# A two-layer transformer block in one kernel: the idle TensorE products between the layers and in the last chain left out

**Profiler page.** How to read it: one execution, slowest core, us unless ns; L and a number is a source line. 1 busy time by engine, 2 the same in 40 slices (tenths; PEclk the granted TensorE clock), 3 DMA queues, 4 the chain that set the end, 5 groups by cost and what they waited for, 6 DMA issues and landing times.

```text
span 1832.0 us, 25541 instructions
## 1 busy us (share of the span) xinstructions
PE 1815.3 (99%) x9070; PEld 1511.2 (82%) x9070; DVE 1046.5 (57%) x1767; ACT 665.0 (36%) x1279; POOL 36.0 (2%) x58
## 2 busy tenths in 40 slices
PE   9999999999999999999999999999999999999998
PEld 7788888888888888878878887888888888888887
DVE  7643434444433788853348865666667666765334
ACT  6533332322223454442226343434433333443222
POOL 0000000000000000000002000000000000000001
PEclk9999999999999999999999999999999999999999
DMA  6322222222232433233338363211212222224332
GB/s 233 121 79 92 80 80 92 80 92 81 80 103 81 137 105 120 95 102 105 100 96 222 108 223 127 79 48 58 80 46 80 82 69 80 69 69 136 117 114 104
DMA packets 54166, 186.16 MB, mean 102 GB/s; under 512 B 6689, under 2 KB 7585, under 8 KB 53601
## 3 DMA queue, kind: packets, MB, share of 16 engines
q1 hardware_dynamic: 49536, 170.78, 27.9%
q0 software_dynamic: 4576, 14.68, 2.9%
HBM read 177.05 MB, written 8.39 MB: 101 GB/s over the span
## 4 chain that ended last, share of the span: by engine, by line
PE 92%; DVE 4%; DVEq 1%; ACT 1%; issue 1%; DMA 0%; SPq 0%; ACTq 0%
PE strip L423 24%; PE strip L425 23%; PE strip L424 23%; PE scores L423 2%; PE scores L424 2%; PE scores L425 2%; PE outputs L425 2%; PE outputs L424 2%; PE outputs L423 2%; PE scores L478 1%; PE scores L530 1%; PE scores L538 1%; PE scores L905 1%; PE scores L534 1%; PE scores L864 1%; PE scores L933 1%
## 5 line engine op out<-in xcount | busy, mean ns | idle before, releaser
L423 PE MATMUL strip<-xh,wh 128*128 128x512 f32 (+1 forms) x1976 | 777.9, 394 | 3.2 <-DVE xl L1891 2.2
L425 PE MATMUL strip<-xh,wl 128*128 128x512 f32 (+1 forms) x1976 | 767.0, 388 | 0.0
L424 PE MATMUL strip<-xl,wh 128*128 128x512 f32 (+1 forms) x1976 | 766.2, 388 | 0.0
L423 PEld LDWEIGHTS strip<-xh,wh 128*128 128x128 f32 x1976 | 371.3, 188 | 78.9 <-DVE xl L1891 3.5
L425 PEld LDWEIGHTS strip<-xh,wl 128*128 128x128 f32 x1976 | 371.0, 188 | 77.5
L424 PEld LDWEIGHTS strip<-xl,wh 128*128 128x128 f32 x1976 | 371.6, 188 | 72.5 <-issue 0.5
L1500 DVE TENSOR_TENSOR wl<-raw,wh 128x1024 fp32r<-128x1024 f32 (+3 forms) x306 | 355.1, 1177 | 112.9 <-ACT wh L1021 111.9
L1021 ACT ACTIVATE wh<-raw 128x1024 fp32r<-128x1024 f32 (+3 forms) x308 | 307.3, 1023 | 117.0 <-PE strip L425 115.9
L1043 ACT ACTIVATE prob<-scores,nms 128x128 f32<-128x128 f32 (+3 forms) x128 | 65.9, 532 | 129.4 <-DVE nms L1548 129.4
L1284 ACT ACTIVATE e_t<-o 128x512 f32 (+1 forms) x29 | 18.3, 632 | 213.5 <-DVE o L1970 109.6
L1508 DVE TENSOR_TENSOR y<-strip,rb 128x512 f32<-128x512 f32 x45 | 31.1, 692 | 75.7 <-PE strip L425 73.1
(11 more groups left out here) (446 smaller groups left out, 1956.8 us busy)
## 6 DMA issues: line engine op xcount, KB each, us to landing
raw<-in_w SPq DMA_DIRECT2D x308, 512.0 KB, 3.2
xn<-o POOLq DMA_DIRECT2D x4, 1024.0 KB, 8.0
xr<-xn POOLq DMA_DIRECT2D x16, 256.0 KB, 3.0
o<-in_xt SPq DMA_DIRECT2D x7, 512.0 KB, 8.5
out<-oh SPq DMA_DIRECT2D x14, 256.0 KB, 2.5
o<-in_xt POOLq DMA_DIRECT2D x13, 256.0 KB, 6.2
raw<-in_w SPq DMA_DIRECT2D x2, 256.0 KB, 4.4
o<-in_xt SPq DMA_DIRECT2D x2, 256.0 KB, 4.6
```

The source lines that it names most:

```text
L423: pe.matmul(out, ah, bh, start=first, stop=False, skip_group_check=shared)
L424: pe.matmul(out, ah, bl, start=False, stop=False, skip_group_check=shared)
L425: return pe.matmul(out, al, bh, start=False, stop=last, skip_group_check=shared)
```

**Old kernel.**

| what | value |
|---|---|
| median of 3 runs | 1833.39 us (1833.16 to 1833.61) |
| the profiled execution's own time | 1833.69 us |
| its span | 1832.0 us |
| TensorE busy | 1815.3 us, 99% of the span |
| VectorE busy | 1046.5 us, 57% |
| ScalarE busy | 665.0 us, 36% |
| DMA, mean over the span | 102 GB/s |

**Reference program.**

```python
    o = jnp.concatenate([o_mla, o_fox], axis=-1) @ w_out
    return x + _rms_norm(o, g_post)
```

```python
        h = _rmsnorm(x, norm_g[l])
        proj = h @ w_in[l]
...
        x = x + jnp.concatenate([y_a, y_b], axis=-1) @ w_out[l]
    return _rmsnorm(x, final_g)
```

**Change tried.** The products at L748, L751 and L1011 are left out. Those at L604 stay. Nothing is put in their place; the constant `WARM_MID` stays without a use.

```diff
@@ -744,11 +744,7 @@
                 half(pe, At(U_OUT1 + 4 + s, i, 4), N_OUT1 + s // 2, s % 2, N_OUT1 + 1 + s // 2 + i * 2)
         pe_token_sums(pe, 3, N_OUT1 + KT)
-        for i in range(2):
-            pe.matmul(sb[3][:, :], ones[:, :], rb[:, :], start=True, stop=True)
         pe_spread(pe, 0, (po,))
-        for i in range(WARM_MID):
-            pe.matmul(px[:, :], ones[:, :], gate[:, :], start=True, stop=True)
         pe_four(pe, U_CMPIN, 3 * KT - 6, sb, summed=(4, 0))
@@ -1007,8 +1003,6 @@
         last_strip(15, 1, range(KT))
         half_sums(1)
-        for i in range(2):
-            pe.matmul(pj[i][:, :], ones[:, :], e_t[:, :], start=True, stop=True)
         half_spread(1, (sb[3], sb[2]))
```

**Forecast.** TensorE, busy 99% of the span, was taken to bound the kernel. Terms 0 + 1.7 + 0 us took the profiled 1833.69 us to 1835.4 us, or 1835.1 us on the median, 0.3 us lower; range 1833.1 to 1837.3 us.

**Outcome.** About level: a run takes 0.16% more time than it did.

| | before | changed |
|---|---|---|
| median of 20 runs | 1833.39 us | 1836.23 us |
| lowest to highest | 1832.76 to 1834.05 | 1835.66 to 1836.94 |
| the profiled execution's own time | 1833.69 us | 1835.97 us |
| its span | 1832.0 us | 1834.3 us |
| TensorE busy | 1815.3 us | 1812.7 us |

The changed kernel takes 2.84 us more, a ratio of 1.0016 with a 95% interval of 1.0009 to 1.0022. The median lies inside the 0.2% that was set as the bound for "the same" (the interval's upper end reaches just past it), but the two sets of 20 runs don't overlap: the change costs something, and it is small.

What follows compares the result with a forecast made beforehand.

Steps and rivals of the forecast that it cites:

- What leaves costs nothing: Idle products at L748, L751 and L1011, 5.8 us of TensorE's time, all lie in waits; removal gives -0.2 to 0 us, taken 0.
- The clock falls in the middle: Between the layers, 7.7 us with almost no wide work before L530 lets TensorE's clock fall; 1.7 us lost, chance 0.50.
- second case: Rival: every gap is under 3.6 us, so the clock falls nowhere; 1833.2 to 1833.7 us, chance 0.35.
- The price of the middle, 1.7 us: Four-strip products from L530 on run at the low clock for 3.5 us; 1.7 us lost, bounds 0.7 to 3.4.
- a rise after 3.5 us of work as at the begin: From L530 on, the clock returns after 3.5 us of full work, as at the program's begin; 1.7 us lost.
- third case: Rival, clearly slower: clock falls before the middle spread and again at the end; price 4.4 to 4.9 us, chance 0.12.
- upper bound of 3.4 us: Middle, from L530 on: the first 3.5 us of work don't suffice for the clock's rise and it takes twice that.
- The price of the end, 0: Last chain: only 3.7 us without a wide product, so no fall assumed; 0 taken, 0.5 to 1.0 us if it fell.
- L998 at the end takes twice as long (then the third): Sign against the forecast: a slow last spread at L998 would point to the third case, 1837.8 to 1838.3 us.
- first case: The forecast: clock falls between the layers, not at the end; 1834.1 to 1836.8 us, most likely 1835.1, chance 0.50.
- Scatter: Whole kernel: the moment of clock changes differs between runs, so executions would lie further apart than the 0.45 us of before.

Runs made afterwards that it cites:

- the middle alone: Only the products between the layers (L748 and L751) left out of the kernel before, L1011 kept: 1836.00 us, 2.6 us over before, ratio 1.0015.
- the last chain alone: Only the products in the last chain (L1011) left out of the kernel before, L748 and L751 kept: 1834.13 us, 0.7 us over before.
- the second profile: Profile from rerunning the changed kernel without further edit: this execution 1836.78 us; median also 1836.78 us, 3.2 us over before, ratio 1.0014.

**Why the prediction was right, and which terms were mis-sized.**

The forecast was 1835.1 us, and 1836.2 was measured: inside the range, on the forecast's side, with a median within 0.2% of before. The range of 1833.1 to 1837.3 us took in everything from no change to 3.9 us more, so lying in it shows little. Of the 2.8 us the forecast had 1.7: one term was too small and one was put at 0.

- **What leaves costs nothing.** Right. The spread still begins when `gate` releases it, 0.34 us after VectorE starts the diagonals, in both places (952.60 to 952.94, 1824.00 to 1824.34), as before (952.77 to 953.11). The idle time before L530 grew to 2.5 us and not to 2.8, since the slow spread ends later.
- **The clock falls in the middle.** Right, and with it the half of the prediction that no row of before could decide: a silence of 1.8 us behind one-column sums was enough, half of the 3.6 us from which the only fall of the earlier trace rows was read; at 953.6 us the second silence, of 2.5 us, hadn't begun. The second case, that nothing falls, is refuted by every profile without the middle's products.
- **The price of the middle, 1.7 us.** The term was mis-sized: 1.5 us in the first profile of the changed kernel, 2.9 in the second, 2.8 in the profile of the middle alone, whose runs have 2.6 us over before. The step that failed is the assumption "a rise after 3.5 us of work as at the begin". It held in the first profile (L530 at 956.9, return near 960.4), and there the price is near 1.7. In the other two the low level held for over 5 us of the four-strip work, and the spread was slow as well, 0.5 us that the forecast had only in its third case. The upper bound of 3.4 us held.
- **The price of the end, 0.** This step was wrong. "The stretch without a wide product is 3.7 us here against 7.7 us in the middle, so I take 0 for it" chose the wrong end of its own range of 0 to 1.0 us, and its reason doesn't hold: with three products behind the spread the clock fell in the middle 2.3 us after the last wide product (948.96 to near 951.2 us). Measured are 0.91 and 0.37 us in the two profiles of the changed kernel, 0.91 in that of the last chain alone, and 0.7 in its median. The working of the price (POOL's branch needs both banks and sets the end) was right.
- **The signs.** The prediction had named "L998 at the end takes twice as long (then the third)" as a sign against itself, and it came: 2.08 us instead of 1.16. Its first case (the clock falls in the middle and not at the end) was met by neither profile of the changed kernel.
- **The third case,** clearly slower, had the mechanism of the second profile: a fall ahead of the spread in the middle (0.54 us, forecast 0.5), a longer low level, a fall in the last chain as well. Its 4.4 to 4.9 us are above the 2.8 and 3.2 us measured because the low level held for some 5 us of the four-strip work and not 7, and the end was slow only in part. That its price was too high is why the range, made for the first case, still holds the result; this much is luck.
- **Scatter.** The Trainium skill (TensorE: Matmul & The Clock Gate, "The HAM clock gate") was cited for changes of the clock whose moment differs from run to run. The profiles agree: the fall in the middle lies near 953.6 in one of the changed kernel and inside 951 to 953 in the other. The 0.45 us of before, though, came from three runs. With 20 runs each the changed kernel spreads over 1.28 us and before over 1.29, so the total scatter did not grow. It grew most without the products behind the spread (2.2 us in 11 runs against 1.1 in 33 of before).

**What to carry to other kernels.**

Products that nobody reads can be worth their place on a TensorE-bound path: here, in waits of a few microseconds ahead of dense work, they cost nothing and save 2.8 us of 1836 (0.15%). In this kernel they had to be wide, half of them saved only part (1.4 us were still lost), and a third one behind the spread with none ahead became the wait itself once the clock was low. At this kernel's begin, which waits for data, they do nothing. So price each group by what its next work waits for, and test each group alone. When you compare two profiles, count from the last common event (here the spread's start) and profile a kernel more than once: two executions of the same code lost 1.5 and 2.9 us in the same place.

**What the runs showed of the hardware that was not expected.**

- The clock fell without a long silence. Without the products ahead of the spread it fell near 952.9 us after one-column sums and 1.8 us of nothing; with three behind the spread it fell 0.5 us after the last one-column sum and 2.3 us after the last wide product.
- It fell with TensorE busy for 2.00 of 2 us and its weight loading for 1.92 to 2.00, when all but the short spread were one-column products.
- It fell about a microsecond after full work had begun again (without the products behind the spread: L530 at 1.16 us, the next group at 1.82).
- The low level held for different times after the same code. In the changed kernel full work ran low for 3.5 us in one execution (956.9 to near 960.4) and for over 5 us in the other, into the stretch after 961.
- In the two profiles of the changed kernel the early fall in the middle goes with a late fall in the last chain (inside 951 to 953, then 1826.3) and the late one with an early one (953.6, then near 1824.0). Two executions are too few to call this a rule, and what sets the moment of a fall stays open.
